# Indexer, query norm and three attention tiles placed between the input projection's weight units

### What is the reference?

```python
h = _rmsnorm(x, g_mix) * (1 + sc2) + sh2
z = h @ w_in                                   # 22 units of 128 columns in the kernel
gq, gk, gv, ga, gr, aq, ak, av, iq, ik, iw = jnp.split(z, _split_points(), axis=-1)
gla_out, sT = _gla_mixer(gq, gk, gv, ga, gr, w_a2, b_a, g_gla, s0)
...
# _gla_mixer: recurrence over blocks of 16 tokens (36 blocks), then
o = _rmsnorm(o.astype(gv.dtype), g_gla).reshape(B, L, GLA_V)
return o * jax.nn.silu(gr), sT.astype(s0.dtype)
...
# _gla_recurrence, one block
A = jnp.where(causal, jnp.einsum('bhtk,bhsk->bhts', q_dec, k_dec), 0.0)
o = jnp.einsum('bhtk,bhkv->bhtv', q_dec, S) + jnp.einsum('bhts,bhsv->bhtv', A, vc)
S = S * jnp.exp(tot)[:, :, 0, :, None] + jnp.einsum('bhsk,bhsv->bhkv', k_end, vc)
...
# _dsa_block: the indexer picks topk keys per query (128 prompt, 80 sample)
logits = jnp.einsum('bqhd,bld->bqhl', iq.astype(f32), ik_all)
score = jnp.einsum('bqh,bqhl->bql', iw.astype(f32), jax.nn.relu(logits))
_, idx = lax.top_k(score, topk)
s = jnp.einsum('bqgrd,bqkgd->bqgrk', qg, kg) * (ATT_HD ** -0.5)
s = s - slopes[None, None, :, :, None] * dist[:, :, None, None, :]
p = jax.nn.softmax(s, axis=-1)
o = jnp.einsum('bqgrk,bqkgd->bqgrd', p, vg)
...
x = x + gt2 * (jnp.concatenate([gla_out, att], axis=-1) @ w_out)
```

### Which lines change?

Six things change. (1) The units after the fourth are written out one by one, each in four quarters of two chunks, and after each quarter a function `between(u, q)` does a piece of other work: the indexer's logits in units 4 to 6, the value transposes in 8, the query and key norm in 11 to 14, and the first 12 attention pairs from unit 14 on. (2) Attention takes the tiles in the order 0, sample, 1, 2, 3, so the first 12 pairs are tiles 0, sample and 1; the tail keeps 8 pairs. (3) The columns of w_in are put in the order ..., AQ, GR, GQ, GK, GV. (4) VectorE's top-eight rounds are dealt out again: the sample and tile 1 first, and tiles 2 and 3 beside the attention pairs, the last six rounds of each between the first six GLA steps of the tail. (5) The GLA steps: ten at the head of the tail, five with each of pairs 13 and 14, then four with each pair. The state products go to acc instead of aux, and the GLA norm (root, reciprocal, spread, scaling, gate) is done per tile of tokens between the steps. (6) The output projection takes the attention chunks first.

```diff
-IQ, IK, GA, AK, AV, AQ, GQ, GK, GV, GR = 0, 2, 3, 4, 5, 6, 10, 12, 14, 18
+IQ, IK, GA, AK, AV, AQ, GR, GQ, GK, GV = 0, 2, 3, 4, 5, 6, 10, 14, 16, 18
+ATTENTION_ORDER = (0, SAMPLE, 1, 2, 3)
-        NORM_PAIR = 18
+        BESIDE_Z = 12
+        FIRST_UNIT = 14
+        MIX_ORDER = (4, 5, 6, 7, 0, 1, 2, 3)
         def gla_steps(p):
-            return [4 * p + n for n in range(4)] if p < 2 else [2 * p + 4, 2 * p + 5] if 2 * p + 4 < STEPS + 4 else []
+            first = 10 + 5 * min(p - BESIDE_Z - 1, 2) + 4 * max(p - BESIDE_Z - 3, 0)
+            if p == BESIDE_Z:
+                return list(range(10))
+            return list(range(first, first + (5 if p < BESIDE_Z + 3 else 4))) if p < PAIRS else []
+        def pair_of(unit, quarter):
+            place_in_order = 4 * (unit - FIRST_UNIT) + quarter - 4
+            return (place_in_order // 2, place_in_order % 2) if place_in_order >= 0 else (-1, place_in_order % 2)
...
 TensorE:
-            for m in range(4 * IDX_HEADS):
...
-            with pe.Fori(2, 5) as i:
-                z_pair(i)
...
+            def between(u, q):
+                if (u, q) == (4, 0):
+                    index_weights()
+                m = 8 * (u - 4) + 2 * q - 2
+                if 0 <= m < 4 * IDX_HEADS:
+                    logits(m)
+                    logits(m + 1)
+                if u == 6 and q >= 2:
+                    decay_inputs(q - 2)
+                if (u, q) == (8, 2):
+                    values_by_token()
+                if (u, q) == (11, 2):
+                    qk_sums()
+                j = 4 * (u - 13) + q
+                if 0 <= j < 5:
+                    qk_spread_out(j)
+                p, half = pair_of(u, q)
+                if p < 0 and (u, q) == (FIRST_UNIT, 3):
+                    pair_scores(0)
+                if 0 <= p < BESIDE_Z:
+                    if half == 0:
+                        pair_begun(p)
+                    else:
+                        pair_ended(p)
...
+            for u in range(4, NZ):
+                pe.wait_ge(z_ready, u - 1 + SPARE)
+                pe.wait_ge(split, Z0 + u + 1 + CREDIT)
+                for q in range(4):
+                    for k in (2 * q, 2 * q + 1):
+                        for m, (w, a) in enumerate(((w_hi, h_hi), (w_hi, h_lo), (w_lo, h_hi))):
+                            for half in range(2):
+                                ins = pe.matmul(acc[:, 2 * (u % 2) + half, 0:HALF], w[:, u % 2, k, :],
...
+                    between(u, q)
...
+            for p in range(BESIDE_Z, PAIRS + 2):
+                steps_here = gla_steps(p)
+                if p == BESIDE_Z:
+                    for n in steps_here:
+                        gla_addition(n)
+                        gla_step(n)
+                        if n == 6:
+                            pair_scores(p + 1)
+                else:
+                    for q in range(4):
+                        if q == 0:
+                            pair_begun(p)
+                        if q == 1:
+                            weigh(p - 2)
+                        if q == 2 and p < PAIRS + 1:
+                            turn(2 * p - 2)
+                        if q == 3 and p + 1 < PAIRS:
+                            pair_scores(p + 1)
+                        for n in steps_here[q:q + 1] + (steps_here[4:5] if q == 3 else []):
+                            gla_addition(n)
+                            gla_step(n)
...
-            product_pair(WOUT, mix_ready, 0)
+            product_pair(WOUT, mix_ready, 0, MIX_ORDER)
 VectorE:
+            selection(SAMPLE)
+            for p in range(BESIDE_Z):
+                far_scores(2 * p)
+                far_scores(2 * p + 1)
+                if p % PER_KV == 0 and p:
+                    inverse_rows(p // PER_KV - 1)
+                if p in (6, 10):
+                    attended((p - 6) // PER_KV)
+                if p < 6:
+                    top_eight(1)
+                    top_eight(2 + p % 2)
+                if p == 5:
+                    selection(1)
+                if p == 6:
+                    gla_inputs()
+                if p == 7:
+                    top_eight(2)
+                    top_eight(3)
+                if p >= 8:
+                    top_eight(2 + p % 2)
+                    top_eight(3 - p % 2)
+                    top_eight(2 + p % 2)
+            for p in range(BESIDE_Z, PAIRS + 1):
+                steps_here = gla_steps(p)
+                if p == BESIDE_Z:
+                    for n in steps_here[0:6]:
+                        gla_step(n)
+                        top_eight(2)
+                        top_eight(3)
+                    selection(2)
+                    far_scores(2 * p)
+                    far_scores(2 * p + 1)
                     inverse_rows(p // PER_KV - 1)
+                    for n in steps_here[6:]:
+                        gla_step(n)
+                    selection(3)
...
```

More of the change, by code:

```diff
@@ L415, in _ @@
             ahead(FFN1, DOWN1, KD)
-            paired(Z0 + 2, NZ)
+            paired(Z0 + 2, NZ - 2)
+            pool.wait_ge(gla_in_ready, 2)
+            pool.wait_ge(split, Z0 + NZ + CREDIT)
+            for r in range(2):
+                if r:
+                    pool.wait_ge(q_zero, 1)
+                rows = slice(GLA_DK * (1 - r), GLA_DK * (2 - r))
+                pool.memset(q_half[rows, :, r, :], 0.0).then_inc(q_zero, 1)
+            pool.wait_ge(q_zero, 2)
+            paired(Z0 + NZ, 2)
             pool.wait_ge(z_ready, NZ + SPARE)
@@ L602, in _, with log_decay @@
-            with act.Fori(6, GR // 2) as i:
-                z_pair(i)
-            act.preload_act_table(ACT.Silu)
-            with act.Fori(GR // 2, NZ // 2) as i:
-                z_pair(i, ACT.Silu)
+            def log_decay():
+                for j in range(2):
+                    act.wait_ge(za_made, j + 1)
+                    ins = act.activation(halves(exp_q[:, j, :]), wide(j), ACT.Identity, bias=b_a[:, j:j + 1])
+                    if j == 0:
+                        ins.then_inc(act_step, 1)
+                        steps[0] += 1
+                settle(ins)
+                for f, scaling, shift in ((ACT.Abs, 1.0, 0.0), (ACT.Exp, -1.0, 0.0), (ACT.Ln, 1.0, 1.0)):
+                    source = exp_q if f == ACT.Abs else exp_k
+                    settle(act.activation(exp_k[:, :, :], source[:, :, :], f, bias=shift, scale=scaling))
+                act.sem_inc(log_ready, 1)
@@ new lines, in queries_apart, with exponential @@
+            def queries_apart():
+                act.wait_ge(gla_in_ready, 2)
+                for r in range(2):
+                    rows = slice(GLA_DK * r, GLA_DK * (r + 1))
+                    act.activation(q_half[rows, :, r, :], z[rows, GQ:GQ + 2, :], ACT.Copy).then_inc(q_apart, 1)
+            def exponential(m):
+                g, kv, r = m // HEADS, m % 2, m // 2 % PER_KV
+                _, nq, nk, _ = TILES[tile_of(m // 2)]
+                act.wait_ge(s_biased, m + 1)
+                if g >= 2 and m % HEADS == 0:
+                    act.wait_ge(inverse_ready, g - 1)
+                head = PER_KV * kv + r
+                act.activation(prob(m)[0:nq, 0:nk], prob(m)[0:nq, 0:nk], ACT.Exp, scale=-1.0,
+                               bias=least[0:nq, m % 4:m % 4 + 1],
+                               accum_out=sums[0:nq, g % 2, head:head + 1]).then_inc(p_exp, 1)
@@ L610, in turned_tile @@
+            with act.Fori(0, 2) as i:
+                z_pair(i)
+            for u in range(4, NZ):
+                for q in range(3):
+                    between(u, q)
+                round_next(Z0 + u + 2, u % 2)
+                act.wait_ge(used, Z0 + u + 1 + CREDIT)
+                act.activation(halves(z[:, u, :]), accumulator(u % 2),
+                               ACT.Silu if GR <= u < GR + 4 else ACT.Copy).then_inc(z_ready, 1)
+                between(u, 3)
             def turned_tile(i):
@@ L656, in turned @@
[L656 to L666, removed]
@@ L705, in _ @@
                 act.activation(h_hi[:, k, :], z[:, AQ + k - 4, :], ACT.Copy).then_inc(mix_rounded, 1)
+            act.wait_ge(gla_done, len(TILES))
+            for k in range(GLA_HEADS):
+                act.activation(h_hi[:, k, :], z[:, GV + k, :], ACT.Copy).then_inc(mix_rounded, 1)
             with act.Fori(0, KD // 2) as i:
@@ L853, in _, with decay_inputs @@
                           start=True, stop=True).then_inc(logit_made, 1)
-            pe.wait_ge(relu_ready, 4 * IDX_HEADS)
-            for j in range(2):
+            def decay_inputs(j):
+                pe.wait_ge(relu_ready, 4 * IDX_HEADS)
                 for half in range(2):
@@ L889, in _, with pair_scores @@
                 ins.then_inc(qk_wide, 1)
-                if j == 1 or j == 3:
-                    z_pair(8 + j // 2)
-            z_pair(10)
+            def pair_scores(p):
+                ti, r = tile_of(p), p % PER_KV
+                t0, nq, nk, _ = TILES[ti]
+                if p:
```

(111 more changed lines are left out.)

495 lines of the change are left out of this document (238 added, 257 removed).

### What did one profiled run look like?

The page is one execution under the profiler, slowest core; times in us unless marked ns, Lnnn a source line. Parts: engine busy times, 40 slices in busy tenths (PEclk is TensorE's granted clock), DMA queues, the critical chain, the costliest instruction groups (busy, mean ns, idle before and its releaser), DMA issues. The chain is left out here.

```text
span 1327.1 us, 23133 instructions
## 1 busy us (share of the span) xinstructions
PE 1243.1 (94%) x8987; PEld 1161.1 (87%) x8987; DVE 721.4 (54%) x1074; ACT 342.9 (26%) x532; POOL 434.2 (33%) x203
## 2 busy tenths in 40 slices
PE   6899999999999978999988887979999999999995
PEld 1599999999999967899966665969999999999995
DVE  3688988888663267588744435783232332322214
ACT  2522212122111133342233443132212212111111
POOL 0234443334434323143241100414333343333432
PEclk9899999999999988899979986989999999999998
DMA  9244444544443324022200010212222222223222
GB/s 379 96 170 159 168 163 158 173 154 152 141 142 85 87 95 152 32 80 71 80 16 2 1 41 1 80 48 80 79 86 88 79 79 79 76 76 88 79 85 81
DMA packets 39155, 132.08 MB, mean 100 GB/s; under 512 B 4724, under 2 KB 5892, under 8 KB 37700
## 3 DMA queue, kind: packets, MB, share of 16 engines
q1 hardware_dynamic: 39108, 131.43, 29.7%
HBM read 128.05 MB, written 3.36 MB: 99 GB/s over the span
## 5 line engine op out<-in xcount | busy, mean ns | idle before, releaser
L390 POOL TENSOR_TENSOR w_lo<-raw,w_hi 128x1024 fp32r<-128x1024 f32 (+2 forms) x182 | 408.5, 2245 | 808.7 <-ACT w_hi L469 808.7
L469 ACT ACTIVATE w_hi<-raw 128x1024 fp32r<-128x1024 f32 (+2 forms) x182 | 175.9, 967 | 806.4 <-PE acc L729 770.1
L729 PE MATMUL acc<-h_hi,w_hi 128*128 128x288 f32 x1760 | 379.1, 297 | 1.6 <-POOL w_lo L390 1.6
L729 PE MATMUL acc<-h_lo,w_hi 128*128 128x288 f32 x1760 | 378.2, 297 | 0.0
L729 PE MATMUL acc<-h_hi,w_lo 128*128 128x288 f32 x1760 | 378.2, 297 | 0.0
L729 PEld LDWEIGHTS acc<-h_hi,w_hi 128*128 128x128 f32 x1760 | 284.9, 190 | 4.7 <-issue 2.8
L729 PEld LDWEIGHTS acc<-h_hi,w_lo 128*128 128x128 f32 x1760 | 285.2, 190 | 0.0
L729 PEld LDWEIGHTS acc<-h_lo,w_hi 128*128 128x128 f32 x1760 | 284.9, 190 | 0.0
L1160 DVE CUSTOM_DVE_ANT_0 aux<-ada,cond_all 128x1024 f32<-128x1024 f32 x112 | 187.3, 1673 | 18.9 <-DMA ada<-w_ada_rows_in 13.1
L729 PE MATMUL acc<-g_hi,w_hi 128*128 128x288 f32 x704 | 150.8, 296 | 0.0
L729 PE MATMUL acc<-g_hi,w_lo 128*128 128x288 f32 x704 | 150.7, 296 | 0.0
(11 more groups left out here) (182 smaller groups left out, 950.3 us busy)
## 6 DMA issues: line engine op xcount, KB each, us to landing
ada<-w_ada_rows_in SPq DMA_DIRECT2D x56, 512.0 KB, 3.3
raw<-w_gate_in SPq DMA_DIRECT2D x44, 512.0 KB, 3.5
raw<-w_up_in SPq DMA_DIRECT2D x44, 512.0 KB, 3.3
raw<-w_down_in SPq DMA_DIRECT2D x32, 384.0 KB, 3.2
raw<-w_in_in SPq DMA_DIRECT2D x22, 512.0 KB, 3.3
raw<-w_down_in SPq DMA_DIRECT2D x32, 320.0 KB, 2.9
ada_units<-w_ada_units_in SPq DMA_DIRECT2D x8, 1024.0 KB, 16.4
raw<-w_out_in SPq DMA_DIRECT2D x8, 512.0 KB, 3.3
```

The source lines that it names most:

```text
L390: pool.tensor_tensor(w_lo[:, slot, 0:nk, :], raw[:, slot, 0:nk, :], w_hi[:, slot, 0:nk, :].bitcast(F32), ALU.subtract).then_inc(split, 1)
L469: act.activation(w_hi[:, slot, 0:nk, :], raw[:, slot, 0:nk, :], ACT.Copy).then_inc(rounded, 1)
L729: ins = pe.matmul(acc[:, 2 * b + half, 0:HALF], w[:, slot, n, :], a[:, k, HALF * half:HALF * (half + 1)], start=first and n == 0 and m == ...
```

### How long did it take before?

| | before |
|---|---|
| median of 3 runs | 1328.23 us (1323.52 to 1329.05) |
| profiled execution | 1329.04 us, span 1327.1 us |
| granted clock, mean over the span | 0.959 |
| TensorE matmul busy | 1243.1 us (94%) |
| VectorE busy | 721.4 us (54%) |
| ScalarE busy | 342.9 us (26%) |
| GpSimd busy | 434.2 us (33%) |

### Did it help?

Slower: a run takes 1.4% more time than it did.

The kernel after takes 1345.96 us (median of 7 runs, 1342.70 to 1349.19) against 1328.08 us before (8 runs): ratio 1.0139, 95% interval 1.0120 to 1.0157. It is 18 us slower. The profiled execution, which is not among the seven, took 1349.44 us with a span of 1347.7 us, a mean granted clock of 0.943 (0.959 before), TensorE busy 1264.1 us, VectorE 716.1 us, ScalarE 350.9 us, GpSimd 433.0 us.

What follows compares the result with a forecast made beforehand. TensorE was taken to bound the whole kernel, with only idle time and granted clock to win. Savings of 8, 5, 5 and 4 us less 10 us lost gave net about 12 us saved: 1316 us, range 1295 to 1337.

Steps and rivals of the forecast that it cites:

- Twelve pairs out of the tail, 32 us, taken as pure gain: Tail: twelve attention pairs, estimated at 32 us as they run there, become about 27 us beside the units, 5 us saved.
- Indexer and pairs between the units: Projection units: indexer put between them saves 8 us; twelve pairs beside them cost about 27 us instead of 32.
- The fear that VectorE, dealt in one fixed order, would hold TensorE in each pair: Pairs beside the units: VectorE's rounds, scores and norm in fixed order hold TensorE 1 us in each of twelve pairs.
- The start of the tail, 5 us: Start of the tail: without the wait for the GLA inputs, 5 us saved.
- The head, 10 us lost "clock included": First six GLA steps of the tail: twelve top-eight rounds moved there lose about 10 us, clock included.
- The 20 us for six steps with two rounds each: Tail's first six GLA steps: two rounds and two state updates make 3.2 to 3.6 us a step, 20 us for six.
- The four us at the end, attention chunks first: End of the kernel, where the clock is 0.72: attention chunks first and a norm per tile save 4 us.
- The other side: VectorE holds TensorE in twelve pairs, tail's head at low clock 35 us: 1340 us; chance of slower by over 0.5%: 0.20.

### Why was the prediction wrong?

The prediction said 1316 us, 12 us faster, and 1295 to 1337 as the range. The kernel came out at 1346 us, 18 us slower.

**The main cause, stated outright.** TensorE loses its full clock in the tail that the change leaves: twelve of the twenty attention pairs are gone from it, ten GLA steps stand alone at its head (the first six with two sorting rounds each), and the clock falls there and three times more behind it. The time lost to the clock in the tail (window length times one minus the granted clock, an estimate) rose from 21 to 53 us. That ate the 26 us of full-clock work which the moved pairs took out of the tail, and 6 us more, so the tail grew from 148 to 154 us while the projection, which took the pairs in, grew by 15. Two runs of the same work show that the clock is what the time goes by. With the rounds moved out of the head and the GLA steps dealt five to each pair from the first step on, the kernel took 1315.1 us, where with the rounds moved alone it took 1343.5: the two tails differ by 27 us, and the lost clock in them by 27 us (25.7 and 52.6). With one VectorE product of the change moved forward at two places it took 1336.2 us, 10 us less, and two of the falls behind the head were gone.

**Twelve pairs out of the tail, 32 us, taken as pure gain: the step that failed.** I priced the pairs as they ran, credited the whole, and allowed a loss of clock only at the head. By the estimate above the pairs did give back 26 us of full-clock time. The term that was missing is the clock lost behind the head: 34 us, where the kernel before lost 12.5 there. In the trace before, the clock was 0.56 in the first 19 us of the tail, then 1.00 for 89 us, in the stretch where pairs and steps alternate. In the kernel after it was 0.54 for the first 42 us, and of the later 112 us 34 were lost to it. A price read in a mixed stretch is not what its removal gives back. Yet taking the pairs out does not by itself force the loss: the run at 1315.1 us has the same twelve pairs beside the units and is 13 us faster than the kernel before. What costs is how the steps, the pairs and VectorE's work that are left are dealt.

**Indexer and pairs between the units: right in their sum; they were not measured apart.** I forecast 8 us saved on the indexer and 27 us for the twelve pairs beside the units, 19 us more together. The stretch went from 151 to 166 us, 15 more. Its clock went from 0.93 to 1.00 and TensorE was idle for 3.6 us of 166. The fear that VectorE, dealt in one fixed order, would hold TensorE in each pair did not come true: from 600 to 686 us TensorE waited 3.0 us in all.

**The start of the tail, 5 us: wrong.** I took its idle time for a wait on the GLA inputs. The time from the last product of the input projection to the first product of the first GLA step is 7.1 us in both kernels (670.3 to 677.4, 685.7 to 692.8). What stands in it is the last unit's copy, the transposes, two copies, the scores and GpSimd's block product, and the change touches none of these.

**The head, 10 us lost "clock included": near in size, but its parts were read the wrong way round.** By lost clock it is 11 us (19.3 in its 42 us against 8.4 in the first 19 us of the tail before). The 20 us for six steps with two rounds each was right: 3.16 us a step, 19 us. But the rounds were nearly free in that place: moved beside units 12 to 14, where VectorE was idle, they gave back 2.5 us in the median (three of ten runs gave 10 us) and 4.1 us in the profile, since at half clock the steps take nearly as long by TensorE's own products. And the clock alone gave back as little: with products of constants in the waits it stayed at 1.00 for the first 30 us and at 0.94 for the next 27, lost clock in the tail fell from 53 to 30 us, and the kernel took 1345.7 us, for the rounds then bound the steps and the filling cost what it won.

**The falls later in the tail: not in the prediction at all.** In the kernel after, TensorE waits 2.8 us until 746.6 us and 2.6 us until 799.3 us for a VectorE product, and behind both waits the clock is at 0.5, for 10 us and then for most of the last 42 us. With that product moved ahead of the pair's scores and step at both places, the first wait was gone and the second was 0.3 us, the clock stood at 1.00 from 733 to 788 us, and the kernel took 1336.2 us: 10 us for an instruction that lasts 0.69 us. The Trainium skill, page "TensorE: Matmul & The Clock Gate", section "HAM oscillation — how this bites in real kernels", describes waits that throttle TensorE again so that each next piece starts cold. The trace agrees in part: its two waits are for VectorE and not for a DMA as on the page, the first fall is gone with its wait, but the last fall came, at 788 us, with the second wait at 0.3 us. And the kernel after has a fall from 775 to 785 us with no wait of over 0.5 us in the 28 us before it. So a wait of this length is one way into the low clock and not the only one.

**The four us at the end, attention chunks first:** not seen. The last finished tile's product to the first product of the output projection went from 4.6 to 2.3 us, but the last 42 us of the tail are at a clock of 0.55, where the last 39 us before were at 0.68. The order of the chunks was not run by itself.

**The other side.** The strongest way to a slower kernel was put at 1340 us: VectorE holds TensorE 1 us in each of twelve pairs, and the head is at the low clock for 35 us and costs 25 us instead of 10. Its own terms add up to 1343, and either figure lies outside the stated range, which ended at 1337. The first half did not happen. The second was near the truth in kind, since the head was at 0.54 for 42 us, but it stopped at the head, and 34 of the 53 us of lost clock lie behind it. That it comes near the measured 1346 us is in part luck.

Of two other suspects one is cleared in part, and one is left without a clear answer. The per-tile norm's root with its table loads, made a plain copy, left the time at 1346.3 us; the reciprocal of that norm, 0.93 us of VectorE's time in the 2.8 us wait, was not taken out. Leaving four more pairs in the tail (eight beside the units, twelve in it) gave 1342.0 us, but its ten runs spread from 1335 to 1351, so that the 4 us may be noise; the ten steps alone were still there.

**What stays open.** The run at 1315 us differs from the one with the rounds moved alone in several things at once: pairs from the first step, five steps beside each pair up to the end, the selections ahead of the tail, and, as it came out, 1.5 us of waits for the finished tiles' products where there were 5.4. They were not run apart. By lost clock some 5 of the 27 us are won before the clock first comes back: that was at 722 us and not at 731, 36 us after the last unit's product although the pairs stood between the steps, where the kernel before needed 20 us. The other 22 lie behind it, where the same kind of work ran at a clock of 0.88 (722 to 808 us) and not of 0.70 (731 to 836 us); whether the even deal or the shorter waits did that was not tried. The moved product was not tried together with this deal, and the state products' new place and the norm per tile were not run apart; they are in the 1315 us run too, so they do not force the loss.

### What carries over to other kernels?

Before taking work out of a stretch, ask what clock the stretch will run at without it: read the granted clock by window, and count as the gain only what is left when the rest runs at half clock. When a serial chain must run, try the independent work dealt evenly between its steps, up to its end, before leaving steps alone: here the two deals of the same work were 28 us apart. Where several engines feed the matrix engine, put the one instruction that it will wait for ahead of work that can wait.

### What did the hardware show that was not expected?

Waits of 2.6 and 2.8 us in a stretch at full clock were followed at once by 0.5, while in the kernel before waits of 1.3 to 1.8 us at 701, 723 and 748 us left it at 1.00. But the length of the wait does not tell all: in the kernel after the clock fell at 775 us with TensorE busy 14.6 of the 15 us before and its one wait there 0.44 us. Once down at the head, the clock stayed down for 40 us in which TensorE was shown busy 29.5 of 42 us. Products of constants, 40 of them between 686 and 726 us, kept it at 1.00 from 686 to 716 us. And chance has a part: the kernel after had the clock at 0.5 from 690 to 737 us, and the run with the moved product, whose head is the same, had it at 1.00 from 701 to 708 us.
